# Encoder block with a PEER mixer: block 1's expert sums split anew between TensorE and VectorE, and its query rotation placed inside the loop of late pieces

## The edit

The ring stays at ten slots. In block 1, for the places of the order before the thirteenth, the digit is raised: 0 becomes 1, 1 becomes 2, 2 becomes 3, and 3 stays. Of the eleven places used there, ten get one VectorE sum more. "rope" of block 1 moves from the head of the order into the loop of late pieces, ahead of piece 6's batches on VectorE and on ScalarE.

```diff
+ROPE_PIECE = 6
+
+ATTENTION_PLACES, FIRST_TAKE = 13, (1, 2, 3, 3)
...
-                if name.startswith("late") and not done:
+                if name.startswith("late") and not done or name == "rope" and done:
                     continue
...
                 if kind != "D":
+                    take = FIRST_TAKE[int(by_dve)] if done and place < ATTENTION_PLACES else int(by_dve)
                     for half in range(2):
-                        sums_of(n - 2 + half, int(by_dve))
+                        sums_of(n - 2 + half, take)
...
-                        dve.wait_ge(*((late_tiles_copied, (LOOP_CH + 2) * LATE) if b else tile_copied(KV_CH + Q_CH - 1, 0)))
+                        dve.wait_ge(*((late_tiles_copied, (Q_CH + 2) * LATE) if b else tile_copied(KV_CH + Q_CH - 1, 0)))
...
             for B in range(EARLY, EARLY + 2 * LATE_PIECES):     # VectorE
+                if B == EARLY + 2 * ROPE_PIECE:
+                    stages("rope", 1)
                 batch(B, LATE_BY_DVE)
...
             for p in range(LATE_PIECES):                        # ScalarE
+                if p == ROPE_PIECE:
+                    stages("rope", 1)
                 for half in range(2):
                     batch(EARLY + 2 * p + half, LATE_BY_DVE)
```

## The program it belongs to

```
proj = x @ w_in                       # q, k, v of both attentions, and the gates
qa, ka = axial_rope(rms_norm(...));   ya = gqa_attention(qa, ka, va)          # 8 heads of 64
qb, kb = rope(...);                   yb = diff_attention(qb, kb, vb, lam)    # 4 heads, 2 softmaxes each
merged = sigmoid(gA) * (ya @ w_proj_a) + sigmoid(gB) * (yb @ w_proj_b)
h   = layer_norm(alpha * x + merged @ w_out)
s   = (h @ w_query) . sub_keys;  experts, gates = product-key top 16 of 8 heads   # 128 experts per token
a   = sum_d h[t, d] * u_table[expert, d]           # the dot
w   = gelu(a) * gate
y   = sum_experts w * v_table[expert]              # the sum
out = layer_norm(alpha * h + y)
```

## The kernel as it stood

| | before |
|---|---|
| median of 3 runs | 1808.15 us (1807.34 to 1814.72) |
| the profiled execution | 1809.12 us, span 1807.3 us |
| TensorE matmul busy | 1389.9 us (77%) |
| VectorE busy | 1306.2 us (72%) |
| ScalarE / GpSimd busy | 396.3 us (22%) / 592.8 us (33%) |
| expert sums on TensorE, L1368 | x1320, 724.1 us |
| dots on VectorE, L915 | x512, 608.9 us |
| expert sums on VectorE, L937 | x182, 233.1 us |
| moved by DMA | 649.65 MB, mean 359 GB/s |

### One profiled run, no edit

One profiled execution on the slowest core, in us unless ns is written; L12 is line 12 of the kernel. 1 busy time (PEld: TensorE's weight loads), 2 busy tenths in 40 slices (PEclk: granted clock), 3 DMA queues, 4 the chain that ended last, 5 costly groups with the idle time before them and its releaser, 6 DMA issues.

```text
span 1807.3 us, 15671 instructions
## 1 busy us (share of the span) xinstructions
PE 1389.9 (77%) x4868; PEld 809.5 (45%) x4868; DVE 1306.2 (72%) x2982; ACT 396.3 (22%) x922; POOL 592.8 (33%) x518
## 2 busy tenths in 40 slices
PE   8998857997998885598887775888787776655664
PEld 7865743873664752244375332343474222111111
DVE  2514279767575588968767897888667979888887
ACT  0133121113442122355111221553101220000000
POOL 0000024333232133343422443535225445544441
PEclk9999988998999988698888888898889897778677
DMA  6544259997889977999999999999999999999996
GB/s 272 233 142 165 110 200 422 421 420 322 337 341 383 389 302 305 369 404 372 410 416 420 403 402 419 390 374 404 416 418 419 382 419 395 421 422 421 422 422 274
DMA packets 98979, 649.65 MB, mean 359 GB/s; under 512 B 10448, under 2 KB 11984, under 8 KB 23248
## 3 DMA queue, kind: packets, MB, share of 16 engines
q0 software_dynamic: 73728, 536.90, 72.7%
q1 hardware_dynamic: 25168, 111.76, 15.8%
HBM read 646.52 MB, written 2.10 MB: 359 GB/s over the span
## 4 chain that ended last, share of the span: by engine, by line
PE 41%; DVE 27%; DMA 24%; issue 4%; ACT 3%; POOL 1%; SPq 0%; DVEq 0%; POOLq 0%
DMA ring<-in_uv,idx 18%; PE psum L1368 13%; DVE ring L915 12%; PE psum L1178 9%; PE psum L1329 6%; DMA proj<-in_w_chunks 4%; PE psum L1163 4%; DVE y_dve L937 2%; PE psum L1234 2%; PE psum L1308 2%; PE psum L1296 2%; DMA wbuf<-in_w_chunks 1%; POOL ring L604 1%; PE psum L1263 1%; PE psum L1251 1%
## 5 line engine op out<-in xcount | busy, mean ns | idle before, releaser
L604 POOL DMA_INDIRECT ring<-in_uv,idx x512 | 592.4, 1157 | 1184.3 <-PE psum L1368 641.6
L1368 PE MATMUL psum<-ring,proj 128*128 128x512 f32 x1320 | 724.1, 700 | 298.5 <-DVE proj L932 169.7
L915 DVE CUSTOM_DVE_ANT_0 ring<-ring,h 128x1024 f32<-128x1024 f32 x512 | 608.9, 1222 | 131.0 <-DMA ring<-in_uv,idx 126.6
L1368 PEld LDWEIGHTS psum<-ring,proj 128*128 128x128 f32 x1320 | 276.3, 220 | 705.8 <-issue 298.0
L1097 ACT ACTIVATE gelu<-dots 128x2 f32<-128x2 f32 x256 | 51.5, 203 | 853.7 <-DVE dots L915 853.1
L937 DVE SCALAR_TENSOR_TENSOR y_dve<-ring,wts,y_dve 128x1024 f32<-128x1024 f32 x182 | 233.1, 1281 | 3.0 <-DVE wts L924 0.5
L1178 PE MATMUL psum<-wbuf,proj 128*128 128x256 f32 x576 | 130.2, 381 | 0.0
L1178 PEld LDWEIGHTS psum<-wbuf,proj 128*128 128x128 f32 x576 | 108.0, 190 | 19.8 <-issue 4.8
L737 DVE TENSOR_REDUCE negmax<-psum 128x1 f32<-128x512 f32 x64 | 42.7, 687 | 100.6 <-PE psum L1234 100.2
L924 DVE TENSOR_TENSOR wts<-gelu,gate 128x2 f32<-128x2 f32 x256 | 40.8, 159 | 59.3 <-ACT gelu L1097 57.7
L1163 PE MATMUL psum<-ring 128*128 128x256 f32 x320 | 72.3, 390 | 6.7 <-DMA ring<-in_w_in 6.7
(11 more groups left out here) (170 smaller groups left out, 1160.2 us busy)
## 6 DMA issues: line engine op xcount, KB each, us to landing
wbuf<-in_w_chunks SPq DMA_DIRECT2D x28, 1024.0 KB, 15.5
proj<-in_w_chunks SPq DMA_DIRECT2D x26, 1024.0 KB, 15.0
ring<-in_w_in SPq DMA_DIRECT2D x17, 1024.0 KB, 9.8
wbuf<-in_w_in SPq DMA_DIRECT2D x12, 1024.0 KB, 9.1
ring<-in_w_chunks SPq DMA_DIRECT2D x10, 1024.0 KB, 5.1
ring<-in_uv,idx POOLq DMA_INDIRECT x512, 12.6
work<-in_w_chunks SPq DMA_DIRECT2D x16, 256.0 KB, 8.8
ring<-in_xT SPq DMA_DIRECT2D x4, 512.0 KB, 6.7
```

Source lines behind the costliest of these rows:

```text
L604: nc.gpsimd.indirect_dma_start(out=slot(n), out_offset=None, in_=uv_d, in_offset=bass.IndirectOffsetOnAxis(ap=idx[c % 2][:, i:i + 1], axis ...
L915: ins = v.tensor_tensor_reduce(out=u, in0=u, in1=h[B // BATCHES % 2][:], scale=1.0, scalar=0.0, op0=ALU.mult, op1=ALU.add, accum_out=dots[ ...
L1368: ins = t_.matmul(bank[j][:], diag_of(n), slot(n)[:, D + j * 512:D + (j + 1) * 512], start=False, stop=False, skip_group_check=True)
```

## Forecast, written ahead of the run

TensorE was taken to set the pace where the change acts. The rotation's 4 us plus the sums' 9 us made 13 us, less a little for the slot ahead of the attention: 1796 us expected, between 1787 and 1806.

## Measured

Change in run time: -0.43%.

| | before | with the change |
|---|---|---|
| median, 12 runs each on one chip | 1808.82 us (1806.98 to 1814.72) | 1802.36 us (1797.70 to 1805.28) |
| ratio, 95% interval | | 0.9957 (0.9947 to 0.9968) |
| the profiled execution's span | 1807.3 us | 1799.9 us |

The account below looks back on a forecast made before the run.

Parts of the forecast that it names:

- TensorE sets the pace beside the attention: After the loop of late pieces the chain of waits runs on TensorE almost alone; busy all 30 us from 460 to 490.
- Nine of the sixteen microseconds that these nine sums cost TensorE are kept: Beside block 1's attention nine sums take 16 us off TensorE, about 14 us go onto VectorE; 9 us counted as gain.
- The sooner rotation brings 4 us net: Loop's end loses 6.10 us of VectorE idle and 7.7 of rotation; piece 6's diagonal comes 6 to 7 us late; net about 4.
- The possible dip of the clock: At piece 6, where TensorE stalls for the late diagonal, its clock may dip; no size given.
- Why the root came late: In the loop, ScalarE reaches the rotation's root only after piece 5's last copy; piece 6's diagonal estimated 6 to 7 us late.
- Less a little: Slot ahead of the attention, where VectorE is the one waited for: a small unsized deduction from the 13 us.
- The way to be slower: TensorE idling between the attention's steps drops its clock below 1.00, lower level for 30 us more, about 1820 us; slower: 0.08.

## Looking back

### Why the prediction was right in direction, and the gain about half of the forecast

The forecast was 1796 us (1787 to 1806) after 1808.15, the measurement 1802.36 us against 1808.82, ratio 0.9957 (0.9947 to 0.9968). The main cause of the gain is that nine expert sums left TensorE beside block 1's attention: with these nine alone, and the rotation left where it was, the kernel took 1802.17 us against 1810.19, ratio 0.9954 (0.9941 to 0.9968), as much as the whole change. The other two things that the change does, the sooner rotation and the tenth sum ahead of the attention, brought nothing together.

- **TensorE sets the pace beside the attention: right.** From block 1's first scores to the first step that waits for VectorE the chain of waits lay on TensorE before and after, 76.6 us before (432.72 to 509.27) and 68.0 with the change (433.09 to 501.04). Five of the nine sums left this stretch. The sums in it took 28.3 us before and 19.7 after, which is the whole difference of 8.6. The raised digit also took 25 diagonals off ScalarE and gave VectorE more of them, and slots came free sooner; no run separates these, but the sums' own time leaves nothing for them to explain in this stretch.
- **Nine of the sixteen microseconds that these nine sums cost TensorE are kept: right for block 1.** From the 56th to the 96th of the 512 expert dots, which cover the attention, the two profiles of before took 149.7 and 147.2 us and those of the change 139.0 and 137.1, a mean difference of 10.4. In whole executions the nine sums alone gave 8.0 us by the medians. The four sums behind the stretch above gave little, about 1.8 us of their 7.1. VectorE is nearly full there (26.3 of 30 us busy from 520 to 550), and the chain holds a load of weights of 15.3 us before and 15.5 after. Ahead of that VectorE had the room: 22.8 of 30 us between 460 and 490, after 15.8.
- **The sooner rotation brings 4 us net: this step failed.** Moved alone it made the kernel no faster, 1811.7 us against 1809.81 (ratio 1.002, 1.0001 to 1.004). The forecast took 13.8 us of VectorE's idle time and rotation off the loop's end and set 6 to 7 us of waiting at piece 6 against it; that would be 7 us, and what lowered it to 4 was not worked out. With the rotation moved alone, TensorE did wait 6.99 us for piece 6's diagonal, but then did a sum in 3.78 us for 1.98 and a tile in 4.80 for 3.62: the loop ended 10.0 us later. From the loop's end to the first scores only 10.2 us were saved, since the last sum ahead of them again ran at the lower clock (3.78 us), and the scores and the first tile then took 4.0 us more than before. The possible dip of the clock was written down and left out of the sum; it came at both ends. In the whole change it was much the same, 9.2 us lost in the loop and 9.4 saved behind it.
- **Why the root came late** is shown. The rotation needs one root from ScalarE, and ScalarE took it behind piece 5's three copies, as forecast. Asked for ahead of them, it kept VectorE 0.27 us and not 5.92, TensorE waited 1.40 us and not 6.98, and the stretch from the loop's second half to block 1's start shrank from 83 or 84 us to 77.2. The kernel then took 1800.72 us, ratio 0.9948 (0.9929 to 0.9967), which isn't clear of the change's own. TensorE met the first scores and the first tile at the lower clock, 4.3 us slower than in the change; why is open, since it waited about as long ahead of them in both (7.22 and 7.15 us).
- **"Less a little" for the tenth sum, the one ahead of the attention: too small where the rotation isn't sooner.** Ten sums moved with the rotation as before gave nothing, 1809.0 us against 1809.81 (0.9974 to 1.0006); with that one sum put back on TensorE the kernel took 1802.17. With it moved, TensorE got the last sum ahead of the scores 1.1 us later, and then that sum, the scores and the first tile ran at the lower clock and took 6.0 us more. In the change itself TensorE works until the loop's end at 419 us and not 409, and the scores ran at or near the full clock (1.98 and 2.18 us in two profiles). So the sooner rotation does about pay for the tenth sum, and that is all it does.
- **How much of the gain arrives at the end** is not settled. The spans of the two pairs of profiles differ by 7.4 and 12.1 us; the twelve runs of either kernel give 6.5 by the medians and, by the ratio's interval, 5.8 to 9.6. The part behind block 1, where nothing was changed, took 1073.2 and 1068.3 us with the change, 1068.8 and 1072.2 without. This scatter of 5 us hides whether a few microseconds of the 10.9 that the change is ahead at the 128th dot are lost there.
- **The way to be slower** that was named, a clock below 1.00 all through the attention, hardly happened: 1.00 from 460 to 490 us, 0.89 from 520 to 550. The Trainium skill, "TensorE: Matmul & The Clock Gate" (Part 1, What's actually happening), says that the clock has just two levels, 1.2 and 2.4 GHz, and that kernels run a varying number of matmuls at the lower one from run to run. The trace agrees: a sum takes 3.78 us or 1.98, and the same first scores took 1.98 us in one profile of the change and 2.18 in the other.

### What to carry to other kernels

Work moved off the engine that holds the chain is worth what that engine's rows say, as far as the receiving engine has idle time between the same two waits; here 10 of 16 us. A stage with a round trip to another engine (VectorE to ScalarE and back for one root) must be placed by what stands ahead of it in that engine's queue, not by when its inputs are ready. Ahead of a stretch in which TensorE sets the pace, work on TensorE isn't a pure cost. Here, with the rotation where it was, one sum taken off it between two waits left the work that counts at the lower clock, and the kernel lost its whole gain. So try first to take sums away inside the stretch and not in front of it.

### What the runs showed of the hardware

- After waits of 4.4 to 7.2 us TensorE's work ran at the lower level of its clock, 3.6 to 3.8 us for four matmuls of 128x512 against 1.98. When it came back differed. With 5.71 us of work between a wait of 3.01 us and one of 2.30 the scores ran at the full level; with 3.78 us of work between waits of 3.01 and 5.35 they ran at the lower one. After waits of 7.15 us and one sum the scores took 1.98 and 2.18 us in the change's two profiles; after 7.22 us and one sum, with the root asked for sooner, they took 3.78.
- Dots 384 to 511, the closing gathers, took 308.7 to 309.6 us in all eight profiles, while the time that TensorE's clock spent at the lower level in them ran from 145 to 165 us. The DMA was at 1.00 to 1.01 of its time from 1480 to 1780 us, and there the lower clock cost nothing that shows.
- A switch of ScalarE's table took 1.28 us, and the root started 0.02 us later. The Trainium skill, "ScalarE: Activation LUTs" (What ACT_TABLE_LOAD costs), gives 1283 ns for the load itself, and the trace agrees; it adds a drain of some 1380 ns to every switch, and here the trace shows none between the copy that ended at 383.87 and the root at 385.19.
